# Products of zeros in TensorE's waits, in a two-layer encoder trunk

### What does this kernel compute?

```python
for layer in range(2):
    h = rms_norm(x, mix_pre_g)
    # h @ w_in -> latent attention, grouped-query attention, differential
    # attention and gates; three branch projections, merged by the gates; @ w_out
    x = x + rms_norm(hybrid_mixer(h, ...), mix_post_g)
    h, m = rms_norm(x, mem_pre_g), rms_norm(mem, mem_norm_g)
    x = x + rms_norm(memory_cross_attention(h, m, ...), mem_post_g)
    h = rms_norm(x, ffn_pre_g)
    if layer == 0: y = swiglu(h, dense weights of width 2816)
    else:          y = top-2-of-8 routed experts, each a swiglu of width 2816
    x = x + rms_norm(y, ffn_post_g)
```

### What does the change do?

GpSimd fills `zeros` first and signals it. TensorE gets a function that multiplies zeros by zeros into one PSUM bank, with no reader. It is called ahead of or between the waits of the stages, with a number of products for each place.

```diff
+        s_zeros = sem("zeros_ready")
...
+            step(nc.gpsimd.memset(zeros[:, :], 0.0))
+            nc.gpsimd.sem_inc(s_zeros, 1)
             step(nc.gpsimd.memset(mhalf[:, :], -0.5))
-            step(nc.gpsimd.memset(zeros[:, :], 0.0))
...
+            def turn_over(n, bank=0):
+
+                for _ in range(n):
+                    T.matmul(ps[:, bank, :], zeros[:, 0:P], zeros[:, :], start=True, stop=True)
...
+            pe.wait_ge(s_zeros, 1)
+            turn_over(8)
             pe.wait_ge(s_ident, 16)
             for L in range(DEPTH):
                 gained_T(ZU)
+                turn_over(2 if L == 0 else 0)
                 split_ready()
...
                 gates = gated()
                 run(gates, 4)
+                turn_over(2)
                 rows_ready()
                 branch_outputs_T()
+                turn_over(2)
                 run(gates)
 
+                turn_over(1)
                 merged = c.acc
                 split_T_by_tile(S1, lambda t: pe.wait_ge(s_acc_free, merged - 2 + 2 * t))
...
                 plain_T(lambda t, h: ZU[:, t, 1024 + P * h:1024 + P * h + P], 8, P)
+                turn_over(1)
                 gained_T(ZU)
+                turn_over(1)
                 split_ready()
...
+                turn_over(5 if L == 0 else 4)
                 gained_T(ZU)
+                turn_over(1)
                 split_ready()
                 if L == 0:
...
                     ffn_end(0, FFN0[0], 0, NT, 0)
+                    turn_over(6, 7)
                     c.done = LAYER0[1]
...
             ins.then_inc(s_acc, 1)
 
+            turn_over(3)
             pe.wait_ge(s_tri, 32)
             rows_ready()
...
+            turn_over(15)
             pe.wait_ge(s_rounds, 1)
             nr = pe.value_load(rounds[0:1, 0:1], min_val=1, max_val=2)
```

### What does the profiler show before the change?

One profiled execution on the slowest core, in us unless ns is written; L12 is line 12 of the kernel. 1 busy time (PEld: TensorE's weight loads), 2 busy tenths in 40 slices (PEclk: granted clock), 3 DMA queues, 4 the chain that ended last, 5 costly groups with the idle time before them and its releaser, 6 DMA issues. The chain is left out here.

```text
span 1993.1 us, 25771 instructions
## 1 busy us (share of the span) xinstructions
PE 1818.1 (91%) x8238; PEld 1454.0 (73%) x8238; DVE 1366.7 (69%) x1712; ACT 1102.5 (55%) x1628; POOL 163.4 (8%) x201
## 2 busy tenths in 40 slices
PE   7899998887999889999888849999999999999994
PEld 6687776676888668787677637777777777777773
DVE  5554575655555565556655548888888888888885
ACT  4444453434444444445435347777777777777773
POOL 2160003000000105200200010000000000000001
PEclk9999999899999889999998969999999999999997
DMA  9447535334555444744343159999999999999993
GB/s 335 150 134 279 171 103 156 102 112 161 177 185 186 145 153 160 295 147 136 126 141 127 64 171 355 369 364 363 361 362 365 364 361 362 363 362 363 356 362 116
DMA packets 309781, 471.59 MB, mean 237 GB/s; under 512 B 15664, under 2 KB 226480, under 8 KB 309712
## 3 DMA queue, kind: packets, MB, share of 16 engines
q1 hardware_dynamic: 296560, 422.84, 62.5%
q0 software_dynamic: 13008, 47.78, 6.9%
q10 hardware_dynamic: 144, 0.07, 0.0%
HBM read 442.31 MB, written 28.31 MB: 236 GB/s over the span
## 5 line engine op out<-in xcount | busy, mean ns | idle before, releaser
L283 DVE TENSOR_TENSOR w_lo<-raw,w_hi 128x1024 fp32r<-128x1024 f32 (+2 forms) x806 | 954.6, 1224 | 267.6 <-ACT w_hi L278 259.3
L278 ACT ACTIVATE w_hi<-raw 128x1024 fp32r<-128x1024 f32 (+2 forms) x806 | 806.0, 1048 | 291.5 <-PE ps L1537 287.1
L1535 PE MATMUL ps<-w_hi,oT_hi 128*128 128x512 f32 (+1 forms) x968 | 399.3, 412 | 27.8 <-DVE oT_lo L1480 9.8
L1537 PE MATMUL ps<-w_hi,oT_lo 128*128 128x512 f32 (+1 forms) x968 | 383.4, 396 | 0.0
L1536 PE MATMUL ps<-w_lo,oT_hi 128*128 128x512 f32 (+1 forms) x968 | 382.4, 395 | 0.0
L1535 PE MATMUL ps<-w_hi,hT_hi 128*128 128x512 f32 (+1 forms) x752 | 307.0, 408 | 28.0 <-DVE hT_lo L996 8.7
L1537 PE MATMUL ps<-w_hi,hT_lo 128*128 128x512 f32 (+1 forms) x752 | 299.8, 399 | 0.0
L1536 PE MATMUL ps<-w_lo,hT_hi 128*128 128x512 f32 (+1 forms) x752 | 299.7, 399 | 0.0
L1535 PEld LDWEIGHTS ps<-w_hi,oT_hi 128*128 128x128 f32 x968 | 185.6, 192 | 81.9 <-issue 16.4
L1537 PEld LDWEIGHTS ps<-w_hi,oT_lo 128*128 128x128 f32 x968 | 185.3, 191 | 41.2
L1536 PEld LDWEIGHTS ps<-w_lo,oT_hi 128*128 128x128 f32 x968 | 186.4, 193 | 32.9
(11 more groups left out here) (211 smaller groups left out, 1475.9 us busy)
## 6 DMA issues: line engine op xcount, KB each, us to landing
raw<-in_moe_w_gate_dram SPq DMA_DIRECT2D x176, 512.0 KB, 5.2
raw<-in_moe_w_up_dram SPq DMA_DIRECT2D x176, 512.0 KB, 6.8
raw<-in_moe_w_down_dram SPq DMA_DIRECT2D x176, 512.0 KB, 5.2
raw<-in_w_in_dram SPq DMA_DIRECT2D x72, 512.0 KB, 4.8
raw<-in_mem_wkv_dram SPq DMA_DIRECT2D x32, 512.0 KB, 5.2
raw<-in_w_branch_dram SPq DMA_DIRECT2D x24, 512.0 KB, 4.6
raw<-in_w_in_dram SPq DMA_DIRECT2D x24, 480.0 KB, 6.3
raw<-in_dense_w_gate_dram SPq DMA_DIRECT2D x22, 512.0 KB, 4.0
```

The lines of the kernel that those rows point to most:

```text
L278: nc.scalar.activation(w_hi[:, hi_slot(us), 0:w], raw_of(us), ACT.Copy).then_inc(s_hi, 1)
L283: nc.vector.tensor_tensor(w_lo[:, hi_slot(us), 0:w], raw_of(us), w_hi[:, hi_slot(us), 0:w].bitcast(f32), ALU.subtract).then_inc(s_lo, 1)
L1535: T.matmul(out, a_hi, b_hi, start=start, stop=False)
L1537: return T.matmul(out, a_lo, b_hi, start=False, stop=stop)
```

### How fast was the old version?

| quantity | value |
|---|---|
| time, median of 3 runs | 1987.6 us (1986.1 to 1990.04) |
| profiled execution, its own time | 1994.72 us |
| span of that profile | 1993.1 us |
| TensorE products busy | 1818.1 us (91%) |
| VectorE busy | 1366.7 us (69%) |
| ScalarE busy | 1102.5 us (55%) |
| mean granted TensorE clock | 0.959 of full speed |
| data moved by DMA | 471.59 MB, mean 237 GB/s |

### What happened to the run time?

The edit saved 0.65% of the run time.

| quantity | before | after |
|---|---|---|
| time, median of 4 runs each | 1987.41 us (1986.1 to 1990.04) | 1974.69 us (1972.46 to 1977.63) |
| profiled execution, its own time | 1994.72 us | 1977.63 us |
| span of that profile | 1993.1 us | 1976.0 us |
| TensorE products busy | 1818.1 us (91%) | 1850.1 us (94%) |
| mean granted TensorE clock | 0.959 | 0.978 |

The ratio of the times is 0.9935, with a 95% interval from 0.9916 to 0.9955: the kernel is 12.7 us faster. Note that TensorE is busier by 32 us and the kernel is still shorter. Busy time counts the zeros, and says nothing here about progress.

A forecast was written before the change was run, and what follows sets the result against it. Up to the router TensorE sets the time, its waits lowering the clock; the routed experts run at 360 GB/s. Gains of 17 us less 3 us for zeros give 1987.6 - 14 = 1973.6 us, between 1963 and 1984 us.

The forecast's parts named there:

- Gates, merge and memory queries: Two 25 us stretches a layer at clock 0.86 and 0.80 lose 8.5 us; half regained, 8.5 us for both layers.
- Transposes and the products behind them: Transposes at 9.65, 472.57 and 675.57 us together lose 4.8 us; products right behind them about 4 us more, an estimate.
- Zeros that overrun: Zeros running over their wait or delaying an eviction's successor: 3 us taken off the 17 us gain.
- The strongest way to the other side: Clock falls anyway in empty waits; 44 zeros outside the router wait overrun some 10 us: 1998 us; slower: chance 0.07.
- Experts pass the gain on: Routed experts, at 360 GB/s nearly the whole time, start earlier by what is gained and pass it on unchanged.

The follow-up runs named there:

- experiments 2 and 5: The changed kernel without the start's ten products of zeros: 1971.02 us, ratio 0.9905; with only those around gates, merge and memory queries: 1978.99 us, ratio 0.9945.

### Why was the prediction right, and where it was not?

The main cause: full-width products of zeros keep TensorE's clock at 2.4 GHz through short waits at the hand-overs of the layers, so that the real products and transposes behind these waits run at full speed. With the products cut to 8 columns, and all else kept, the kernel took 1987.72 us, a ratio of 0.9993 to the kernel before, where the whole change had 0.9935 and in a second set of runs 0.9900; the granted clock from 975 to 1100 us was 0.90 with 8 columns and 0.99 with the whole change. With only the products around the gates, the merge and the memory queries it took 1978.99 us, 9.0 us less than the kernel before beside it.

**The forecast of 1973.6 us against 1974.69 us: right in sign and size.** The second set of runs had 1969.19 us against 1987.98 us. The change is thus worth 13 to 19 us; the forecast of 14 us is at the lower end of that. Its terms came out less well than their sum: the one for the transposes was too large, and the one for the gates, merge and memory queries probably too small, so the closeness of the number is in part luck.

**Gates, merge and memory queries: 8.5 us forecast, right in cause, its size half a guess.** The prediction took half of what the granted clock of two 25 us stretches lost (0.86 and 0.80). After the change these read 1.00 and 0.93, and a kernel with these products alone was 9.0 us faster, with an interval from 7 to 15 us. By the profiles it is 3.6 to 8.6 us in layer 0 and 5.7 to 7.4 us in layer 1, thus 9 to 16 us. The reason given for the half, that not all waits are filled, is seen in one place: a wait of 2.06 us at the memory queries, in the middle of the transposes, got no zeros, and there the clock still fell (0.50 from 387.5 to 389.2 us). In the profile after, the sixteen transposes behind it took 2.30 us in layer 0 and 2.83 us in layer 1, where sixteen transposes took 1.97 us at 2.4 GHz (at 439.80 us of the kernel before, granted clock 1.00). But 1.00 and 0.93 leave only 1.75 us of the 8.5 us of that layer, far less than half.

What the low clock cost in layer 0 can be estimated from the two traces. From 326 to 473 us the kernel before has a granted clock of 0.91: it shows 0.50 for 27.5 us, of which TensorE stood idle for 4.4 us and was busy for 23.1 us. Products of 512 columns start 0.43 us apart there, and 0.23 us apart where 1.00 is shown, so that these 23.1 us lose about 11 us; with the 0.99 of the kernel after in the same stretch most of it should come back. The starts moved by 8.5 us: the estimate agrees in direction and is somewhat too large.

**Transposes and the products behind them: 8.8 us forecast, too large.** The step took three groups of transposes (at the start, ahead of the dense mixer, at the turn from layer 0 to layer 1) to be worth 4.8 us, and the products behind them 4 us more. Ahead of the dense mixer and at the turn of the layer the transposes fell from 3.40 and 3.67 us to 2.29 us, and those two stretches became 0.97 and 1.23 us shorter in all five profiles that have zeros there. The products behind them add nothing. At the dense mixer they ran at full speed before the change already. At the turn of the layer they were slow before and are fast after, but the kernel after then waits twice for a weight unit that is not split yet. The first two of these lines are from the kernel before, the other three from the kernel after:

```profile
477.74 0.39 PE L1536 MATMUL ps<-w_lo,hT_hi 128*128 128x512 f32 x1
681.22 0.60 PE L1536 MATMUL ps<-w_lo,hT_hi 128*128 128x480 f32 x1
675.31 0.38 PE L1538 MATMUL ps<-w_lo,hT_hi 128*128 128x480 f32 x1
678.31 0.49 PE L1537 MATMUL ps<-w_hi,hT_hi 128*128 128x480 f32 x1 [0.47 <-DVE w_lo L284]
681.77 0.48 PE L1537 MATMUL ps<-w_hi,hT_hi 128*128 128x480 f32 x1 [0.58 <-DVE w_lo L284]
```

At the start the transposes fell from 3.65 to 1.91 us, and in the profile after nothing remained of it: TensorE was 2.06 us ahead at 22 us and then waited 2.39 us for a weight unit, which ScalarE could not split before its DMA landed. In three other profiles with these products 0.7 to 1.6 us of the lead were left at 40 us, behind waits of 0.68 to 2.37 us. The times show no worth: with the start's ten products left out the ratio was 0.9905, with them 0.9935 and 0.9900. What the sum left out are the transposes ahead of the router, behind a wait of 4.39 us, where the change brings 0.9 us, and the counts behind them, where it brings 1 us. Without the gates', merge's and memory's products all the other places together brought 5.9 us (1983.57 against 1989.49 us), with an interval from 3 to 10 us; the long waits and the counts add up to 4.1 us by the profiles.

**Zeros that overrun: 3 us forecast, about right in kind.** Eight products at the start outlast their wait by 2 us in the profile after. In the layers the zeros ended ahead of their eviction (waits of 0.61 to 1.04 us were left), except at the memory queries, where one product, partly at the low clock, filled the whole wait of 0.82 us that was there in layer 1. A product took 0.86 us, not the 0.92 us that the prediction took from instructions of 256 columns. Its two instructions a product, and its doubling at the low clock, are in the trace: these instructions start 0.43 us apart at a granted clock of 1.00, and 0.85 us apart at 0.50 (the two of the product at 387.52 us). Neither 0.86 nor 0.92 us fits into 0.82 us, so the single product there could not fit even at full clock. The strongest way to the other side, zeros that run at 1.2 GHz throughout and overrun by 10 us, did not come: behind the start, only those at the memory queries (1.91 and 1.83 us for one, 1.02 us elsewhere) and the three ahead of the router's counts (4.52 us) show the low clock.

**Experts pass the gain on: right.** From 1270 to 1870 us of the kernel before the DMA moved 361 to 365 GB/s. The gather of the first expert's rows began 15.97 us earlier in the profile after and the span was 17.1 us shorter; about 3 us of both lie between the router's counts and the gather, where the kernel with 8 columns, which gains nothing, was 2.9 us shorter too.

**What the prediction left out: one program's executions differ by the same clock.** At a wait of 1.4 to 2.7 us the clock falls in some executions and not in others: behind the wait of 1.73 us at 76 us, with no zeros near, the products take 1.6 us longer in five of eight profiles (granted clock 0.50 from 77 to 79 us in the kernel before). The kernel before took 1983.71 to 1996.74 us in 11 runs, with mean granted clocks from 0.966 to 0.959; its slowest run had the lowest clock. The two sets of the whole change differ by 5.5 us with no edit between them. Between the profiles before and after this gave shifts of 1.6 us with no zeros near, among them one at 290 us against the kernel after and one at 450 us for it. At the start the profiles differ too: 13 slow products in the kernel before, 14 and 8 in two kernels with no zeros there (experiments 2 and 5).

### What carries over to other kernels?

Where TensorE sets the time and waits 1 to 6 us at hand-overs, read the granted clock of the stretch and the duration of the first products behind each wait (0.80 against 0.50 us here): products of zeros that ended just ahead of the wait's end made these products fast again, and seven a layer brought 9 us. They showed no gain where a DMA sets the end of the stage (the start), and none where they ended well ahead of the wait's end (fifteen ahead of the experts, 3.05 us early). Ask also what stands behind the fast products: at the turn of the layer a wait for the split weights took back what they had gained. Judge such a change by several sets of runs, since one and the same program moved by 5.5 us between two sets.

### What did the runs show of the hardware?

- Products of the same number with 8 instead of 512 columns left the granted clock at 0.90 in the stretch of layer 1 where the full ones gave 0.99.
- The profile gives a granted clock of 1.00 for the first 25 us of the kernel before, while its products started 0.40 us apart there up to 21.5 us and 0.215 us apart behind it. At this start the durations tell the clock, the column does not.
- At the gather of the first expert's rows the clock was low behind a wait of 3.05 us (1.97 us for eight transposes, as in the kernel before; granted clock 0.50 from 1156 to 1158 us), though 13.12 us of uninterrupted zeros stood ahead of that wait.
- The levels that the text calls 2.4 and 1.2 GHz stand in the trace as rates. In the kernel after, at a granted clock of 0.50, split products of 480 columns start 0.40 us apart (36 to 38 us) and those of 384 columns 0.32 us apart (56.3 to 58.5 us): 1.2 columns a ns. At 1.00 those of 384 and 512 columns start 0.173 and 0.227 us apart: the 128 columns more take 0.054 us, 2.4 columns a ns.
- An fp32 product that is not split has two instructions in these traces: 118 for the 59 products of zeros, and x2 for each of the five count products at 1150 us of the kernel before. Each pass of a split product (x1) and each transpose (x16 for sixteen) has one.
